# Gate products of two heads paired into 256 columns, head 0's gates moved, and one modulation row computed in another layer

**Profile.** The page is one execution under the profiler, slowest core; times in us unless marked ns, Lnnn a source line. Parts: engine busy times, 40 slices in busy tenths (PEclk is TensorE's granted clock), DMA queues, the critical chain, the costliest instruction groups (busy, mean ns, idle before and its releaser), DMA issues.

```text
span 4615.5 us, 81647 instructions; the slowest of 8 cores (4596.5 to 4615.5 us)
## 1 busy us (share of the span) xinstructions
PE 4360.1 (94%) x31612; PEld 2481.2 (54%) x31612; DVE 1628.9 (35%) x3145; ACT 1319.3 (29%) x2429; POOL 481.2 (10%) x465
## 2 busy tenths in 40 slices
PE   4778899999999999999999899999999999999999
PEld 1446666567744444444445566766774444444444
DVE  1632222333356335111574323133335733511123
ACT  1624453222323222000233455422232222200011
POOL 1221110100000002222000110000000000222200
PEclk8899999999999999999999999999999999999999
DMA  9739975744485667336765466554448566733643
GB/s 180 182 51 112 129 85 92 105 72 49 71 224 188 140 154 169 55 55 100 223 186 86 71 95 92 72 69 60 50 64 220 192 144 156 169 58 55 94 172 137
DMA packets 599094, 539.77 MB, mean 117 GB/s; under 512 B 384655, under 2 KB 530319, under 8 KB 575031
## 3 DMA queue, kind: packets, MB, share of 16 engines
q0 software_dynamic: 321888, 239.09, 38.2%
q1 hardware_dynamic: 276826, 295.45, 21.9%
HBM read 617.72 MB, written 100.78 MB: 156 GB/s over the span
## 4 chain that ended last, share of the span: by engine, by line
PE 87%; DMA 5%; DVE 2%; issue 2%; ACT 2%; another core or an unknown queue 0%; POOL 0%; SPq 0%; DVEq 0%; ACTq 0%; POOLq 0%
PE PS L290 83%; PE PS L288 4%; ACT R L300 2%; DMA RG<-w_mod 1%; DVE RG L309 1%; DMA W<-w_mod 1%; DMA R<-VR 1%; DMA RG<-sg_w_out 1%; DMA RG<-RG 1%; DVE RG L312 1%; DMA VR<-R 0%; DMA R<-tb 0%; PE PS L1469 0%; POOL RG L312 0%
## 5 line engine op out<-in xcount | busy, mean ns | idle before, releaser
L300 ACT ACTIVATE R<-PS 128x512 bf16<-128x512 f32 (+4 forms) x1760 | 892.9, 525 | 2469.0 <-PE PS L290 1620.2
L290 PE MATMUL PS<-W,RG 128*128 128x128 bf16 (+3 forms) x13952 | 1516.0, 262 | 71.1 <-DMA W<-ab_w_in 15.5
L290 PE MATMUL PS<-RG,W 128*128 128x512 bf16 x6528 | 1500.6, 380 | 34.0 <-DVE RG L309 23.4
L290 PEld LDWEIGHTS PS<-W,RG 128*128 128x128 bf16 x13952 | 1047.2, 98 | 551.9 <-issue 104.1
L290 PE MATMUL PS<-RG 128*128 128x512 bf16 x4320 | 1012.3, 377 | 43.2 <-DMA RG<-RG 41.6
L290 PEld LDWEIGHTS PS<-RG,W 128*128 128x128 bf16 x6528 | 631.1, 98 | 756.7 <-issue 75.1
L290 PEld LDWEIGHTS PS<-RG 128*128 128x128 bf16 x4320 | 423.4, 98 | 507.5 <-issue 47.3
L312 DVE TENSOR_TENSOR RG<-PS,R 128x512 bf16<-128x512 f32 (+1 forms) x192 | 129.8, 690 | 767.9 <-PE PS L290 749.9
L300 ACT ACTIVATE RG<-PS 128x2048 bf16<-128x2048 f32 (+2 forms) x127 | 161.2, 1282 | 658.7 <-PE PS L290 653.9
L288 PE MATMUL PS<-R 128*128 128x129 bf16 (+2 forms) x2928 | 342.7, 226 | 2.9 <-ACT R L300 2.9
L290 PE MATMUL PS<-R 128*128 128x128 bf16 (+3 forms) x1332 | 307.1, 290 | 15.1 <-ACT R L300 15.1
(11 more groups left out here) (95 smaller groups left out, 2063.0 us busy)
## 6 DMA issues: line engine op xcount, KB each, us to landing
W<-w_mod POOLq DMA_DIRECT2D x56, 1024.0 KB, 10.1
RG<-w_mod POOLq DMA_DIRECT2D x40, 1024.0 KB, 10.3
W<-ab_w_in POOLq DMA_DIRECT2D x80, 512.0 KB, 9.1
VR<-R SPq DMA_DIRECT2D x128, 256.0 KB, 4.0
W<-sg_w_in POOLq DMA_DIRECT2D x32, 1024.0 KB, 13.4
R<-VR SPq DMA_DIRECT2D x32, 1024.0 KB, 7.9
XB<-R SPq DMA_DIRECT2D x20, 1024.0 KB, 3.8
R<-XB SPq DMA_DIRECT2D x20, 1024.0 KB, 6.0
```

Source lines behind the costliest of these rows:

```text
L290: P.op("pe", lambda e: e.matmul(o, lhsT, rhs, start=start, stop=stop), r=r, w=w, sig=sig)
L300: P.op("act", lambda e: e.activation(out=o, in_=i, func=func, **kw), r=r, w=w, wp=wp)
```

**Timings so far.**

- median of 3 runs: 4632.4 us (4628.69 to 4632.84)
- the profiled execution: 4617.16 us, span 4615.5 us
- cores: 4596.5 to 4615.5 us, mean granted TensorE clock 0.983 to 0.986
- busy share of the span: TensorE 94%, VectorE 35%, ScalarE 29%, GpSimd 10%
- matmuls: 31612

**Task.**

```
for l in range(4):
    mod = silu(c) @ w_mod[l] + b_mod[l]              # 3 rows of 2048
    shift, scale, gate = split(mod, 3)
    h = rmsnorm(x, g_pre[l]) * (1 + scale) + shift
    y = mla_band_mixer(h, ...) if l % 2 == 0 else spatial_gating_mixer(h, ...)
    x = x + gate * rmsnorm(y, g_post[l])

def mla_band_mixer(h, ...):
    cq, ckv, kr, bq, bk, bv, gate = split(h @ w_in)  # gate: 16 heads x 128 columns
    # heads 0-7: low-rank q and kv, rotary parts, chunk-causal attention over all 2048 tokens
    # heads 8-15: attention over the own and the 8 previous chunks of 64, with a bias
    y = concat(oa, ob) * silu(gate)
    return y @ w_out
```

**Patch.** Gates of heads 0 to 13 are made for two heads at once. `gate_pair(n, tg)` is two groups of 32 matmuls with 256 moving columns; a group covers two token tiles and two heads, and VectorE multiplies it in two halves. The weights of a pair come in two loads (`head_gate`), asked for at the start of the odd head before. An even head's fill holds chunks 1 to 3 of its pair, the odd head before it chunk 0. Heads 14 and 15 stay single.

For head 0, `head0` now puts half a pair's gates after the second and after the fourth rotary group of a chunk, and k, values and q behind. Nothing of it stands ahead of the loop but chunk 0, among which the `tail` steps are spread. Since blocks 9 and 11 of `Y` hold gates earlier, they can't hold a bias row any more: the row's bias is loaded into `acc` at head 7, and the second layer's mod row moves from the first attention layer to the first gated layer, where steps 4 to 10 take 2, 2, 2, 2, 2, 3 and 3 slices. At the start of the kernel the input tiles from tile 4 on wait for the low-rank weights instead of the q weights.

```
@@ wg_at, head_gate
+        def wg2_at(n, h):
+            return (16 if n < 8 else 8, 20)[h]
...
+            if n < 14:
+                for h in range(2):
+                    a = wg2_at(n, h)
+                    wload(Wb(a, 4).rearrange("p (k c) -> p k c", c=256), ab_w_in[i, h * 1024:(h + 1) * 1024, 3904 + n * 128:4160 + n * 128], WT(a, 4))
+                return
@@ gate_pair
+                for half in range(2):
+                    t0 = 4 * tg + 2 * half
+                    items = []
+                    for j in range(2):
+                        for kc in range(16):
+                            def f(b, last, t=t0 + j, j=j, kc=kc):
+                                a = wg2_at(n, kc // 8)
+                                o = a * 512 + (kc % 8) * 256
+                                mm(bank(b)[:, j * 256:(j + 1) * 256], H[:, kc, tile(t)], W[:, o:o + 256], kc == 0, kc == 15,
+                                   r=[GT[hr][kc][t]] + WT(a, 4), w=[PS_t[b]], sig=last)
+                            items.append((f, 0.51))
...
+                        th = Rf(TANH, 2)
+                        act(th, bank(b), AF.Tanh, r=[PS_t[b]], w=RT(TANH, 2), scale=0.5)
+                        for x in range(2):
+                            i0, i1 = [v.rearrange("p (j x d) -> p j x d", x=2, d=128)[:, :, x, :] for v in (th, bank(b))]
+                            stt("dve", Y[:, n + x, t0 * 128:(t0 + 2) * 128].rearrange("p (j d) -> p j d", d=128), i0, 1.0, i1, ALU.add, ALU.mult,
...
@@ plan
-                own = [gate_fill(n, tg) for tg in range(1, 4)]
+                if n < 14:
+                    own = [gate_pair(n, tg) if n % 2 == 0 and n else [] for tg in range(1, 4)]
+                else:
+                    own = [gate_fill(n, tg) for tg in range(1, 4)]
...
-                return out + gate_fill(n + 1, 0)
+                if n % 2 == 1:
+                    out += gate_pair(n + 1, 0) if n + 1 < 14 else gate_fill(n + 1, 0)
+                return out
@@ head0 and what stands ahead of the loop
+                return (qr_group(t) + qr_group(t + 1) + g2[:h] + qr_group(t + 2) + qr_group(t + 3) + g2[h:]
+                        + qk_fill(0, "k", tg) + va_fill(0, tg) + qk_fill(0, "q", tg))
...
-            gates = [f for tg in range(n_gate) for f, c in gate_fill(0, tg)]
-            every = len(gates) // (len(tail) + 1)
+            first = [f for f, c in head0(0)]
+            every = 72 // (len(tail) + 1)
@@ the loop over jobs
-                        if n + 1 < 16:
+                        if n % 2 == 1 and n < 13 or n in (13, 14):
                             ldg(n + 1)
...
+                        if n == 7 and n_b:
+                            assert n_b == 8 and mq[n_a][1] == 0
+                            dma("sp", acc[:], strip_rows(b_mod[mq[n_a][0], 0:2048]), w=[acc_t])
@@ odd_layer
-            per = [0, 0, 0, 0, 2, 1, 1, 1, 1, 1, 1, 0]
+            per = [0, 0, 0, 0, 2, 2, 2, 2, 2, 3, 3, 0] if len(mods) == 16 else [0, 0, 0, 0, 2, 1, 1, 1, 1, 1, 1, 0]
@@ startup
-                loadx(t, r=RT(28, 1) if t == 4 else ())
+                loadx(t, r=WT(0, 1) if t == 4 else ())
@@ whole
-                        mods = [(0, 2), (1, 1), (1, 2), (1, 0), (2, 1)]
+                        mods = [(0, 2), (1, 1), (1, 2), (1, 0)]
...
-                    mods = [(3, 2, s) for s in range(8)] if last else [(2, 0, s) for s in range(8)]
+                    mods = [(l + 1, k, s) for k in (1, 0) for s in range(8)] if not last else [(3, 2, s) for s in range(8)]
```

More of the change, by code:

```diff
@@ L360, in mod_load, with mod_mm @@
             wload(buf.rearrange("p (k c) -> p k c", c=2048), w_mod[l, s * 256:(s + 1) * 256, k * 2048:(k + 1) * 2048], toks)
-        def mod_mm(l, k, s, buf, toks, b, gtile, gtoks):
-            if s == 0:
+        def mod_mm(l, k, s, buf, toks, b, gtile, gtoks, early=False):
+            if s == 0 and not early:
                 dma("sp", gtile, strip_rows(b_mod[l, k * 2048:(k + 1) * 2048]), w=gtoks)
@@ L376, in mod_mm @@
                 tt("dve", acc[:], acc[:], bank(b), ALU.add, r=[PS_t[b], acc_t], w=[acc_t])
-            if s == 3:
+            if s == 3 and not early:
                 tt("dve", acc[:], acc[:], gtile, ALU.add, r=[acc_t] + gtoks, w=[acc_t])
@@ L608, in wg_at @@
         def wg_at(n):
-            return 16 + 4 * (n % 2) if n < 8 else (8, 20)[n % 2]
+            return (8, 20)[n % 2]
+        def wg2_at(n, h):
+            return (16 if n < 8 else 8, 20)[h]
         def wvb(kc):
@@ L716, in tok_group, with gate_pair, done @@
                 return group(items, done)
+            def gate_pair(n, tg):
+                out = []
+                for half in range(2):
[9 more added lines that the diff above has]
+                            items.append((f, 0.51))
+                    def done(b, t0=t0):
+                        th = Rf(TANH, 2)
[3 more added lines that the diff above has]
+                            stt("dve", Y[:, n + x, t0 * 128:(t0 + 2) * 128].rearrange("p (j d) -> p j d", d=128), i0, 1.0, i1, ALU.add, ALU.mult,
+                                r=[PS_t[b]] + RT(TANH, 2), w=gt(yr, [n + x], [t0, t0 + 1]))
+                    out += group(items, done)
+                return out
             def gate_fill(n, tg):
@@ L915, in m_mm @@
                 b = falloc()
[L916 to L921, removed]
+                mod_mm(*mq[k], buf, toks, b, Wf(30, 2), WT(30, 2), k >= n_a)
             def head_tiles(n, g):
@@ L1043, in even_layer, with qr_group @@
             tail, qr_mm, qr_done = todo
+            def qr_group(t):
+                return group([(lambda b, last, kc=kc: qr_mm(t, kc, b, last), 1.0) for kc in range(4)], lambda b: qr_done(t, b))
             def head0(tg):
[L1047 to L1058, removed]
-            rr["n"] = 6
-            gates = [f for tg in range(n_gate) for f, c in gate_fill(0, tg)]
-            every = len(gates) // (len(tail) + 1)
-            for k, f in enumerate(gates):
-                if k % every == 0 and tail:
+                g2 = gate_pair(0, tg)
+                h = len(g2) // 2
+                t = 4 * tg
+                return (qr_group(t) + qr_group(t + 1) + g2[:h] + qr_group(t + 2) + qr_group(t + 3) + g2[h:]
+                        + qk_fill(0, "k", tg) + va_fill(0, tg) + qk_fill(0, "q", tg))
+            rr["n"] = 6
+            first = [f for f, c in head0(0)]
+            every = 72 // (len(tail) + 1)
+            for k, f in enumerate(first):
+                f()
+                if k % every == every - 1 and tail:
                     tail.pop(0)()
-                f()
             assert not tail
-            rr["n"] = 8
             set_ones(0)
             set_ones(1)
-            for f, c in head0(0):
-                f()
+            rr["n"] = 8
             LA = 3
```

5 lines of the change are left out of this document (2 added, 3 removed).

**Outcome.** Change in run time: -1.1%.

The changed kernel took 4577.65 us (the median of four executions, three of them at 4568.48 to 4580.88), the kernel before 4630.55 in the same series: ratio 0.9885, 95% interval 0.9856 to 0.9915, so 39 to 67 us less. In a second series (run a0_after) the same two gave 0.9928 (0.9906 to 0.9951), 23 to 44 us less. In some executions the cores of a die show a lower granted clock throughout and take longer, so all ratios here, the ranges of times and the profiles are of executions without that. The time is that of the slowest of eight cores, so for single terms I use stretches of the trace, as medians over the cores.

The account below looks back on a forecast made before the run. TensorE was taken as the bound, through matmuls, idle stretches and low clock. Pairing -9, head 0 idle -23 and clock -12, moved row -14, switches -5, odd heads +5, start -4 gave -62 us: 4632.4 to 4570, range 4542 to 4612.

Parts of the forecast that it names:

- Pairing, -9: Attention gates: 7168 products of 128 columns become 3584 of 256, each product saved worth 2.5 ns, 9 us in all.
- The rival of a larger fixed cost: Gate products: fixed cost ten times 2.5 ns, so 90 us saved instead of 9, 4489 us; chance 0.01.
- Head 0, idle -23 and clock -12: Both heads 0: gates cover the transpose chain, saving 23 us idle including just before the heads, and 12 of low clock.
- only changes its waits: Head 0: short waits still drop the clock, transposes stay late; idle -5, clock 0, 4600 us; chance 0.13.
- The moved row, -20 in heads 7 to 10: First attention layer: eight mod slices leave heads 7 to 10, which saves 20 us, lower bound 12.
- The moved row, +6 in the gated layer: First gated layer: eight mod products cost 4.4 us and later weights delay two steps; +6, upper bound 20.
- the last two steps begin some 1 us late: First gated layer: second weight load landing 13.4 us after issue, at 58.0 us against a step of 57.2.
- the moved row costs what it saves: Late weights cost 10 us in each of two gated-layer steps, heads 7 to 10 gain only 12; 4596 us, chance 0.04.
- Fewer switches, -5: Heads 1 to 6, both layers: odd heads lose two 0.62 us waits at gate-to-short-group switches; 5 us saved, bounds 0 and 9.
- Odd heads run dry, +5: First attention layer, heads 1, 3, 5: shorter odd heads wait for mod slices and gate loads; +5 us, bounds 0 and 20.
- The rival's 76 us: Heads 1, 3, 5 starve for mod slices, losing 76 us if landings are 14.7 us apart, so slower; chance 0.07.
- Start, -4: Kernel start: the 15.49 us wait for low-rank weights shrinks to about 2, a later wait follows; -4 us, bounds 0 and -12.

Follow-up runs that it names:

- a0_after: The changed kernel itself, measured again on the chip of the second series; ratio 0.9928 to the kernel before.
- e2: The changed kernel with each 256-column gate product split into two of 128, same groups, places, banks and loads; ratio 0.9928 to the kernel before.
- e1: The changed kernel with head 0's gates ahead of each chunk's first rotary group, k, values and q between rotary groups; ratio 1.0047 to the kernel before.
- e3: The changed kernel with slices, and so the next weight column's loads, earlier in each gated-layer step; ratio 0.9895 to the kernel before.
- e5: The changed kernel with mod slices in heads 1 to 5 of the first attention layer given fewer to odd, more to even heads; ratio 0.9929 to the kernel before.

**Why the prediction was right, and where it was not.**

The sign, the range and the place of the gain were right. The sum was too large: -62 us, where the profiled executions show -42.7. The forecast of 4570 came within 8 us of the median all the same, because the profiled execution of before lay 15 us under its median and that of after only 3: luck, not working. In the second series it would have been some 29 us too low (0.9928 x 4632.4 = 4599).

- *Pairing, -9*: right. Some 9 us by e2. The rival of a larger fixed cost falls. The Trainium skill ("TensorE: Matmul & The Clock Gate", section "Back-to-back issue gap") gives about 81 ns for a product of 128 columns in a real kernel, by which e2 would have lost, as an estimate, 100 us; the trace disagrees, with 55.6.
- *Head 0, idle -23 and clock -12*: right in mechanism and in both sums. Idle time fell by 23.9 us and 12.2 came from the clock on core 5. That the idle sum fits so closely is in part luck: of the 38 us that remain, the working puts some 7 ahead of the two first scores and some 31 in the heads, and the trace has 17.4 and 20.7. Ahead of the scores the rotary groups wait 2.5 to 3.1 us, not 1.2, and the six low-rank products do not fill these waits. Taken over eight cores the two stretches up to head 1 are 6.8 and 5.0 us shorter with 10.1 more of gates in each, -32. e1 shows that the order does it. The rival "only changes its waits" falls: the short waits came (1.0 to 2.5 us), but in both profiles of the changed kernel no fall of the clock begins within the heads. The forecast left 6.8 of 18.8 us for falls of the clock; they begin ahead of the first score, where the clock is 0.94 and 0.97 on core 5.
- *The moved row, -20 in heads 7 to 10*: right. Heads 7 to 15 lost 34.1 us here and 14.0 in the other layer, which had no row to lose: -20.1, and the stretch is now as long as the other layer's (546.8 and 546.7).
- *The moved row, +6 in the gated layer*: wrong, +15.3. The step that failed is "the last two steps begin some 1 us late". The later load landed 13.1 to 18.2 us after its issue on the eight cores, not 13.4, and even where it took 13.1 and 13.7 (core 3) TensorE waited 1.5 and 2.0 us. On core 6 the waits were 6.5 and 2.5 us, followed by 6.8 and 3.4 us at 1.2 GHz, which the term did not have. e3 takes all of this away. The rival "the moved row costs what it saves" named the mechanism, with 10 us in each step; it was 5 as a median, and over 14 in one step of a0's slowest core. This is also the one sign of being wrong that the prediction named and that came: idle time in the gated layer's last two steps.
- *Fewer switches, -5*: wrong. In the second attention layer, where TensorE hardly waits for slices, heads 1 to 6 are 2.6 us shorter, and 1.9 of that is the cheaper products: 0.7 instead of some 2.5. The waits for a bank there, core 5, before and after:

```profile
PE PS L290 <- DVE RG L309: 14.8, 17, 1.4
PE PS L290 <- DVE RG L309: 13.3, 12, 1.7
```

  Five of the six waits are gone, but the others are longer, 1.1 us in the mean instead of 0.9. That the longer evacuation of a paired bank does this is argued, not tried apart.
- *Odd heads run dry, +5*: the size is near, +5.9, and +7.8 with the cheaper products counted in, but the mechanism named is at best a part: the waits are in heads 1 and 2 above all and none is in head 3, and e5, which takes slices out of the odd heads, leaves the sum of the waits where it was. So that the size fits is luck, and what sets these waits is open. The stretch spreads from core to core, 308.2 to 329.9 us where the kernel before had 306.3 to 324.7. The rival's 76 us did not come: slices land 10.5 to 16.5 us after issue, but two are under way at a time, so the 14.7 us between landings from which it decides were not reached.
- *Start, -4*: too large, some 2. The wait of 15.49 us became one of 9.79 for VectorE:

```profile
161.10 1.86 PE L1499 MATMUL PS<-acc,W 128*128 128x128 bf16 x16 [9.79 <-DVE W L312]
```

TensorE goes on at 161.10 instead of 159.13 us on these two cores, and on core 6 the last two low-rank kv steps start at 255.12 us where they started at 254.80 before. But the cores enter this stage up to 5 us apart. From the first product of that line (L1499, L1469 before) to the last low-rank q product it is 122.5 us as the median of the eight cores, before 124.3. So the second wait is there as forecast, and only the gain was mis-sized. No run tried this edit alone.

The 19 us by which the sum was too large are, as far as the stretches tell: 9 in the gated layer, 4 of switches if both layers are alike, 2 at the start, 3 in heads 1 to 6.

**What to carry to other kernels.**

When a wait for a chain over other engines ends an engine's work, put independent work of the chain's length between its start and its reader; that was worth more than three times the cheaper products, and the wrong order gave all of it back. When work is moved into a stage that has no idle time, count what its loads push back in that stage's queue: ask for the stage's own next weights earlier by as much. A forecast by terms is to be judged term by term: here the distance between profiled execution and median hid 12 of 19 us.

**What the runs showed of the hardware.**

Short waits do not all cost the clock: the first layer's head 0 has 16 waits of up to 1.4 us within 80 us at a granted clock of 1.00, while the single wait of 2.54 us at 2118 us, after long unbroken work, was followed by 3.4 us at 0.50. The Trainium skill ("TensorE: Matmul & The Clock Gate", section "A second HAM failure mode: psum-queue depth-cycling") has small idles between bank groups make the clock fall again and again; in the two profiles of the changed kernel no fall begins within a head 0. Ahead of its first score the clock falls at most twice, behind waits of 2.4 to 3.1 us (0.94 and 0.97 on core 5).

Work with few slices among it repeats nearly to 0.1 us from run to run (546.7 us for nine heads, by the median). Heads 1 to 6 take 295.4 to 301.1 us by core in the second attention layer, with 16 slices, and spread over 22 us (308.2 to 329.9) in the first, with 24. So on this kernel much of what sets the slowest core apart is when loads land, and a term of 10 us is seen better in stretches than in ratios.
